# Layer 1's last gate: where the final norm's roots and scalings stand between the gate's units

## The chip, the cores and the metric

One core of a Trainium2 chip runs the kernel. The metric is the device time of one execution in microseconds (us). Engines go by their short names: PE (TensorE), DVE (VectorE), ACT (ScalarE), POOL (GpSimd), SP (SyncE, which issues most transfers).

## What is computed

A decoder trunk of two layers on 1024 tokens of 1024 features, all in float32. Each layer is a mixer (attention in layer 0, gated linear attention in layer 1), a squared-ReLU MLP and a gated input embedding. After them stands the final norm. The end of the reference is what the change is about:

```
def rmsnorm(x, g):
    y = xf * lax.rsqrt(jnp.mean(xf * xf, axis=-1, keepdims=True) + EPS)
    return (y * g.astype(jnp.float32)).astype(x.dtype)
...
        gate = jax.nn.sigmoid(rmsnorm(h, norm_ple[i]) @ w_ple_gate[i])
        h = h + gate * (p[i] @ w_ple_proj[i])
    return rmsnorm(h, norm_final)
```

## The kernel before, in words

Activations lie transposed: h is 8 tiles (feature blocks, number o) of 128 features by 1024 tokens. A product of float32 accuracy is three matmuls (L508 to L510) over parts "hi" and "lo" of both operands. An output tile of the gate product takes 8 contraction blocks, so 24 matmuls.

The last gate of layer 1 does tiles 0 to 3 in halves of 512 tokens each. Tiles 4 to 7 are kept for the end ("late", LATE = 4) and are walked **by groups of tokens** instead: GROUPS_LATE is 512, 256 and 256 tokens. A *late unit* k (0 to 11) is tile 4 + k % 4 of group k // 4. So units 0 to 3 are the 512-token group (group 0), 4 to 7 group 1, and 8 to 11 group 2. After unit 3, group 0 of h is complete, and its final norm can be made while the later groups are still in the gate.

Nothing schedules this: each engine has its own stream, written out by hand, and waits on semaphores. For one late unit k the work goes around four engines:

- PE (L894 to L905): waits until unit k - 2 has been taken out of its PSUM bank (unit_free), then does 24 matmuls. After units 5 and 9 stand the *late sums* of groups 0 and 1 in its stream (L886: ones times sumsq, the sum of squares over the features), and after unit 11 those of group 2. These have a second part for the last square, which POOL does not add (L890).
- DVE (L2231 to L2244): the *take* (L2235, zt = product times the gate norm's rstd), later the *multiplication* by the projected embedding (L2239) and the *addition* to h (L2240).
- ACT (late_gates, L1449): between take and multiplication the *sigmoid* (L1454), and after the addition the *square* (L1458). The *root* of a group is Ln (L1465) and Exp (L1467), which need another table of functions than the sigmoid; ln_exp_tables (L1092) loads it, and the next sigmoid loads its own again (a load on L1454).
- POOL (L1058 to L1063): adds the square to sumsq.

The *scalings* of the final norm (final, L2228) multiply h by gain and root on DVE. Those of group 0 (8 instructions of 512 tokens) stand in pairs behind the additions of units 7 to 10 (table SCALED). Those of groups 1 and 2 (16 of 256 tokens) stand behind everything. SP writes h out two tiles at a time once both are scaled (L499): 12 writes.

Group 0's root stands behind the square of unit 6, the roots of groups 1 and 2 together behind the square of unit 11.

Of the kernel before, what the change touches and what calls it, by code (L numbers as in the profile page):

```python
# [27 lines left out]
ACT = mybir.ActivationFunctionType  # L28
# [4 lines left out]
D = 1024  # L33
SEQ = 1024
KT = D // P
# [30 lines left out]
LATE = 4  # L66
GROUPS_LATE = [(0, HALF), (HALF, HALF // 2), (HALF + HALF // 2, HALF // 2)]
LATE_UNITS = LATE * len(GROUPS_LATE)
FIRST_LATE = PANELS - LATE
LATE_SQUARES = 16 * 6 + 2 * (KT - LATE)  # L70

SCALED = {7: (0, 1), 8: (2, 3), 9: (4, 5), 10: (6, 7)}


def late_tile(k):

    return (KT - LATE + k % LATE,) + GROUPS_LATE[k // LATE]
# [141 lines left out]
def build_trunk(nc, x_t, p_t, panels, pairs, gains, b_f, lam_vec, g_sub, w_gk, b_gk, g_on, out_t):  # L219
# [3 lines left out]
    with ctx:  # L223
# [13 lines left out]
        def sb(name, shape, dt=F32):  # L237
            return ctx.enter_context(nc.sbuf_tensor(name, shape, dt))

        def sem(name):  # L240
            return ctx.enter_context(nc.semaphore(name))
# [34 lines left out]
        h, prob = m["h"], m["prob"]  # L276
# [6 lines left out]
        rstd = sb("rstd", [P, SEQ])  # L283
# [5 lines left out]
        zt, zs, cm, q1_rest = m["zt"], m["zs"], m["cm"], m["q1_rest"]  # L289
# [29 lines left out]
        gemm_ps = ctx.enter_context(nc.psum_tensor("gemm_ps", [P, 2, HALF], F32))  # L319
# [7 lines left out]
        unit_ready, unit_free = sem("unit_ready"), sem("unit_free")  # L327
        x_hi_ready, x_lo_ready = sem("x_hi_ready"), sem("x_lo_ready")
        sq_ready, sq_added = sem("sq_ready"), sem("sq_added")
        norm_sum, norm_ms, norm_root = sem("norm_sum"), sem("norm_ms"), sem("norm_root")  # L330
# [21 lines left out]
        sig_ready, h_ready, o_gated = sem("sig_ready"), sem("h_ready"), sem("o_gated")  # L352
# [50 lines left out]
        def late_hi(k):  # L403
            return a_hi[:, k]

        def late_lo(k):
            return a_hi[:, LATE + k]

        def late_bank(n):
            return s_ps[:, n // 2, n % 2 * HALF:n % 2 * HALF + GROUPS_LATE[n][1]]  # L410
# [94 lines left out]
        def _(pe):  # L505
# [242 lines left out]
            def rest_of_layer(layer):  # L748
# [4 lines left out]
                def folded_pair(c, q):  # L753
                    pair = PAIRS * folded_chunk(layer, c) + q
                    read = 6 * (pair - 1)
                    for j, (_, _, bank, start) in enumerate(FOLD):
                        pe.wait_ge(blk_lo_ready, BLOCKS * pair + j + 1)
                        if j == 0 and pair:
                            pe.wait_ge(fold_read, read + 2)
                        if j == 1 and pair:  # L760
                            pe.wait_ge(fold_read, read + 5)
                        if j == 2:
                            pe.wait_ge(m1_ready, pair + 1)
                        if j == 4 and pair:
                            pe.wait_ge(fold_read, read + 6)
                        if j == 5:
                            pe.wait_ge(fold_read, read + 6 + 1)
                        if j == 6:
                            pe.wait_ge(fold_read, read + 6 + 4)
                        for kk in range(2):  # L770
                            if q == 0 and (j == 0 or kk == 1):
                                pe.wait_ge(hid_lo_ready, hid_base(layer, c) + BLOCKS * kk + j + 1)
                            last = product(BANK[bank], blk(whi, layer, j)[:, kk], blk(wlo, layer, j)[:, kk],
                                           hid_hi[:, j, kk], hid_lo[:, j, kk], start and kk == 0, kk == 1)
                        last.then_inc(fold_done, 1)
# [118 lines left out]
            for k in range(LATE_UNITS):  # L894
                _, c, size = late_tile(k)
                pe.wait_ge(w_lo_ready, FIRST_LATE + k % LATE + 1)
                pe.wait_ge(unit_free, 2 * FIRST_LATE + k - 1)
                for kk in range(KT):
                    w = slice(kk * P, (kk + 1) * P)
                    last = product(gemm_ps[:, k % 2, 0:size], late_hi(k % LATE)[:, w], late_lo(k % LATE)[:, w],  # L900
                                   b_hi[:, kk, c:c + size], b_lo[:, kk, c:c + size], kk == 0, kk == KT - 1)
                last.then_inc(unit_ready, 1)
                if k % LATE == 1 and k > LATE:
                    late_sums(k // LATE - 1)
# [162 lines left out]
        def _(act):  # L1067
            steps = Chain(act, a_step)
            A = nc.scalar.activation
            eps = colc[:, EPSC:EPSC + 1]  # L1070
# [20 lines left out]
            def ln_exp_tables():  # L1091
                nc.scalar.preload_act_table_set("natural_log_exp_and_others")  # L1092
# [350 lines left out]
            def late_w_hi(k):  # L1443
                n = FIRST_LATE + k
                act.wait_ge(w_loaded[n % 2], 16 * (n // 2 + 1))
                act.wait_ge(unit_ready, 2 * (PLAN[1]["ple"] + 4))
                A(late_hi(k), wraw[:, n % 2].rearrange("p k m -> p (k m)"), ACT.Copy).then_inc(w_hi_ready, 1)

            def late_gates():  # L1449
                for k in range(LATE_UNITS):  # L1450
                    o, c, size = late_tile(k)
                    act.wait_ge(unit_free, 2 * FIRST_LATE + k + 1)
                    act.wait_ge(sq_added, LATE_SQUARES + k - 1)
                    A(zs[:, k % 2, 0:size], zt[:, k % 2, 0:size], ACT.Sigmoid).then_inc(sig_ready, 1)  # L1454
                    if k + 2 < LATE:
                        late_w_hi(k + 2)
                    act.wait_ge(h_ready, 16 + 2 * (KT - LATE) + k + 1)
                    A(zs[:, k % 2, 0:size], h[:, o, c:c + size], ACT.Square).then_inc(sq_ready, 1)  # L1458
                    if k == LATE + 2 or k == LATE_UNITS - 1:
                        ln_exp_tables()  # L1460
                        for n in (0,) if k == LATE + 2 else range(1, len(GROUPS_LATE)):
                            c, size = GROUPS_LATE[n]
                            r = rstd[:, c:c + size]
                            act.wait_ge(norm_sum, 2 * 6 + n + 1)
                            A(r, late_bank(n), ACT.Ln, scale=1.0 / D, bias=eps).then_inc(norm_ms, 1)  # L1465
                            act.wait_ge(norm_ms, 2 * 6 + n + 1)
                            A(r, r, ACT.Exp, scale=-0.5).then_inc(norm_root, 1)  # L1467


            act.dma_start(h[:, 0, half_cols(0)], x_t[0, :, half_cols(0)]).then_inc(x_first, 16)  # L1470
# [50 lines left out]
            for half in range(2):  # L1521
# [6 lines left out]
                if half == 0:  # L1528
                    w_hi(Idx(st["heads"] + 25))
            rest_of_layer(1)  # L1530
            late_gates()


        @block.vector
        def _(dve):
            steps = Chain(dve, v_step)
            V = nc.vector
# [363 lines left out]
            def late_w_lo(k):  # L1901
                n = FIRST_LATE + k
                dve.wait_ge(w_hi_ready, n + 1)
                V.tensor_tensor(late_lo(k), wraw[:, n % 2].rearrange("p k m -> p (k m)"), late_hi(k),
                                ALU.subtract).then_inc(w_lo_ready, 1)
# [317 lines left out]
            def final(n, tiles):  # L2223
                c, size = GROUPS_LATE[n]
                dve.wait_ge(norm_root, 2 * 6 + n + 1)
                for o in tiles:
                    out = h[:, o, c:c + size]
                    V.scalar_tensor_tensor(out, out, gcol[:, 6 * KT + o:6 * KT + o + 1], rstd[:, c:c + size],  # L2228
                                           ALU.mult, ALU.mult).then_inc(final_ready, 1)

            for k in range(LATE_UNITS):  # L2231
                o, c, size = late_tile(k)
                z, out = zt[:, k % 2, 0:size], h[:, o, c:c + size]
                dve.wait_ge(unit_ready, 2 * FIRST_LATE + k + 1)
                V.tensor_tensor(z, gemm_ps[:, k % 2, 0:size], rstd[:, c:c + size], ALU.mult).then_inc(unit_free, 1)  # L2235
                if k + 2 < LATE:
                    late_w_lo(k + 2)
                dve.wait_ge(sig_ready, SIG_GATE1 + 2 * (KT - LATE) + k + 1)
                steps.link(V.tensor_tensor(z, zs[:, k % 2, 0:size], pp[:, o, c:c + size], ALU.mult))  # L2239
                V.tensor_tensor(out, out, z, ALU.add).then_inc(h_ready, 1)  # L2240
                if k in SCALED:
                    final(0, SCALED[k])
            for n in range(1, len(GROUPS_LATE)):
                final(n, range(KT))  # L2244

# [78 lines left out]
```

## Time and profile before

| | |
|---|---|
| time, median of 3 runs | 2670.74 us (2670.69 to 2671.97) |
| the profiled execution's own time | 2668.54 us |
| its span in the profile | 2666.9 us |
| PE busy | 2600.9 us (98%) |
| DVE busy | 1697.1 us (64%) |
| ACT busy | 1055.3 us (40%) |
| POOL busy | 774.6 us (29%) |

The profile is of one execution. Start times in its rows are microseconds from the start of the span, and the time of the execution is the span and 1.6 us around it. Matmuls are pipelined, so a row of 0.28 us stands for a shorter step from one matmul to the next. The late units are the last 60 us of the span.

### The profile page before, as it was taken

Reading aid. Unit: us, or ns where it says so; the run is one execution under the profiler, and the core shown is the slowest. Engines: PE = TensorE matmul, PEld = TensorE weight load, DVE = VectorE, ACT = ScalarE, POOL = GpSimd, SP = SyncE. Lnnn points to the kernel's source line nnn. Section 1 sums busy time; section 2 is a strip of 40 time slices with the busy share of each in tenths; the row PEclk is TensorE's granted clock in tenths of the full one; section 3 lists DMA queues with packets and bytes.
Section 4 is the critical chain, followed back from the end, with each engine's and each line's share of the span. In section 5 each row is a group of like instructions: output and inputs, shape, how many; then the busy total and the mean of one; then the engine's idle time right before and its main releaser. Section 6 shows DMA issues by size and latency. Waiting matters only on the chain.

```text
span 2666.9 us, 33291 instructions
## 1 busy us (share of the span) xinstructions
PE 2600.9 (98%) x12328; PEld 2155.4 (81%) x12328; DVE 1697.1 (64%) x2472; ACT 1055.3 (40%) x1770; POOL 774.6 (29%) x666
## 2 busy tenths in 40 slices
PE   7999999899999999999999999989999999999997
PEld 6788888788888888888878888878888888888886
DVE  7677555645666766675665657664567766667555
ACT  6555433433333333334442333353333333333433
POOL 2000000023555555543120000002355554554211
PEclk9999999999999999999999999999999999999998
DMA  3000000121111111111221111012111111111122
GB/s 132 30 25 28 29 24 24 56 79 40 56 56 56 48 48 52 59 55 60 83 95 40 32 32 31 24 59 84 41 63 54 50 48 48 56 56 56 48 79 71
DMA packets 40621, 140.52 MB, mean 53 GB/s; under 512 B 4448, under 2 KB 6512, under 8 KB 40480
## 3 DMA queue, kind: packets, MB, share of 16 engines
q1 hardware_dynamic: 37536, 128.73, 15.2%
q0 software_dynamic: 2224, 7.54, 0.8%
q10 hardware_dynamic: 720, 2.36, 0.2%
q8 instruction: 90, 1.47, 0.2%
q14 instruction: 51, 0.42, 0.1%
HBM read 129.70 MB, written 8.91 MB: 52 GB/s over the span
## 4 chain that ended last, share of the span: by engine, by line
PE 72%; issue 16%; DVE 6%; ACT 4%; DMA 1%; POOL 0%; DVEq 0%; ACTq 0%; SPq 0%; POOLq 0%
PE gemm_ps L508 15%; PE gemm_ps L510 14%; PE gemm_ps L509 14%; PE s_ps L508 8%; PE s_ps L510 7%; PE s_ps L509 7%; PE to_ps L509 1%; PE to_ps L510 1%; PE to_ps L508 1%; PE to_ps L614 1%; ACT prob L1164 1%; DVE wlo L1543 1%; ACT whi L1078 1%; DVE h L2228 0%; DVE prob L1665 0%
## 5 line engine op out<-in xcount | busy, mean ns | idle before, releaser
L508 PE MATMUL gemm_ps<-b_hi,whi 128*128 128x512 f32 x1216 | 474.7, 390 | 0.0
L510 PE MATMUL gemm_ps<-b_hi,wlo 128*128 128x512 f32 x1216 | 473.1, 389 | 0.0
L509 PE MATMUL gemm_ps<-b_lo,whi 128*128 128x512 f32 x1216 | 473.0, 389 | 0.0
L508 PE MATMUL gemm_ps<-a_hi,whi 128*128 128x512 f32 x1024 | 424.9, 415 | 20.9 <-DVE a_lo L1552 10.9
L510 PE MATMUL gemm_ps<-a_hi,wlo 128*128 128x512 f32 x1024 | 403.0, 394 | 0.0
L509 PE MATMUL gemm_ps<-a_lo,whi 128*128 128x512 f32 x1024 | 401.8, 392 | 0.0
L508 PE MATMUL s_ps<-hid_hi,whi 128*128 128x512 f32 x784 | 305.0, 389 | 0.0
L509 PE MATMUL s_ps<-hid_lo,whi 128*128 128x512 f32 x784 | 305.0, 389 | 0.0
L510 PE MATMUL s_ps<-hid_hi,wlo 128*128 128x512 f32 x784 | 305.0, 389 | 0.0
L1543 DVE TENSOR_TENSOR wlo<-wraw,whi 128x1024 fp32r<-128x1024 f32 x158 | 215.1, 1361 | 131.7 <-ACT whi L1078 131.1
L509 PEld LDWEIGHTS gemm_ps<-b_lo,whi 128*128 128x128 f32 x1216 | 228.3, 188 | 48.2 <-issue 1.0
L508 PEld LDWEIGHTS gemm_ps<-b_hi,whi 128*128 128x128 f32 x1216 | 228.3, 188 | 48.2 <-issue 1.0
L510 PEld LDWEIGHTS gemm_ps<-b_hi,wlo 128*128 128x128 f32 x1216 | 228.3, 188 | 47.3
L508 PEld LDWEIGHTS gemm_ps<-a_hi,whi 128*128 128x128 f32 x1024 | 194.4, 190 | 61.8 <-issue 20.7
L1078 ACT ACTIVATE whi<-wraw 128x1024 fp32r<-128x1024 f32 x158 | 166.2, 1052 | 186.3 <-PE s_ps L510 92.5
L1017 POOL TENSOR_TENSOR h<-h,u 128x512 f32<-128x512 f32 x112 | 183.8, 1641 | 190.3 <-DVE u L1978 190.3
L1012 POOL TENSOR_TENSOR hid_raw<-hid_raw 128x512 f32<-128x512 f32 x112 | 162.9, 1455 | 238.5 <-ACT hid_raw L1313 234.5
L1928 DVE SCALAR_TENSOR_TENSOR zt<-gemm_ps,rstd 128x512 f32<-128x512 f32 x128 | 88.1, 688 | 222.3 <-PE gemm_ps L510 214.2
L510 PEld LDWEIGHTS gemm_ps<-a_hi,wlo 128*128 128x128 f32 x1024 | 193.5, 189 | 43.1
L509 PEld LDWEIGHTS gemm_ps<-a_lo,whi 128*128 128x128 f32 x1024 | 194.5, 190 | 32.5 <-issue 1.4
L943 POOL COPY sumsq<-zs 128x512 f32<-128x512 f32 x12 | 10.6, 887 | 676.9 <-ACT zs L1089 676.9
L1962 DVE TENSOR_TENSOR h<-s_ps,h 128x512 f32<-128x512 f32 x224 | 154.4, 689 | 68.9 <-PE s_ps L510 67.3
(286 smaller groups left out, 4569.9 us busy)
## 6 DMA issues: line engine op xcount, KB each, us to landing
wraw<-panels SPq DMA_DIRECT2D x162, 512.0 KB, 3.5
wraw<-pairs SPq DMA_DIRECT2D x56, 512.0 KB, 3.5
h<-x_t SPq DMA_DIRECT2D x11, 512.0 KB, 5.4
h_spill<-h POOLq DMA_DIRECT2D x8, 512.0 KB, 3.1
h<-h_spill SPq DMA_DIRECT2D x8, 512.0 KB, 4.7
h<-x_t ACTq DMA_DIRECT2D x4, 512.0 KB, 11.7
p_raw<-p_t POOLq DMA_DIRECT2D x2, 1024.0 KB, 5.5
out_t<-h SPq DMA_DIRECT2D x4, 512.0 KB, 2.8
```

Source lines behind the costliest of these rows:

```text
L508: nc.tensor.matmul(out, hi_w, hi_x, start=start, stop=False, skip_group_check=True)
L509: nc.tensor.matmul(out, hi_w, lo_x, start=False, stop=False, skip_group_check=True)
L510: return nc.tensor.matmul(out, lo_w, hi_x, start=False, stop=stop, skip_group_check=True)
L614: last = nc.tensor.transpose(turned(i, g, diff)[:, (j - 4 * g) * P:(j - 4 * g + 1) * P], prob[:, 1 if diff else i % 2, j * P:(j + 1) * P], ...
L943: nc.gpsimd.tensor_copy(sumsq[:, half], zs[:, half]).then_inc(sq_added, 1)
L1012: nc.gpsimd.tensor_tensor(out, in0, in1, op).then_inc(x_sums_ready, 1)
L1017: nc.gpsimd.tensor_tensor(out, out, u, ALU.add).then_inc(fold_added, 1)
L1078: A(whi[:, p.parity], wraw[:, p.parity], ACT.Copy).then_inc(w_hi_ready, 1)
L1164: A(prob[:, pair, 0:n], s_ps[:, pair, 0:n], ACT.Exp, bias=colc[:, NEG + c:NEG + c + 1], accum_out=colc[:, L + c:L + c + 1]).then_inc(exp_r ...
L1543: V.tensor_tensor(wlo[:, p.parity], wraw[:, p.parity], whi[:, p.parity], ALU.subtract).then_inc(w_lo_ready, 1)
L1928: V.scalar_tensor_tensor(zt[:, half], bank(half), 0.0, rstd[:, half_cols(half)], ALU.max, ALU.mult).then_inc(unit_free, 1)
L1962: V.tensor_tensor(out, BANK[FOLD[j][2]], out, ALU.add).then_inc(fold_read, 1)
```

## The change

- ROOTED, a new table, puts a group's root behind one square: group 0 behind unit 5's (before: unit 6's), group 1 behind unit 9's (before: unit 11's), group 2 behind unit 11's.
- SCALED spreads group 0's eight scalings over units 6 to 11 as 1, 2, 1, 1, 2, 1, and they now stand between a unit's take and its multiplication (before: behind its addition).
- Units 10 and 11 are interleaved: on ACT sigmoid, sigmoid, square, square; on DVE take, scalings, take, scaling, and then both multiplications and additions.
- A take from unit 2 on also waits for the addition of unit k - 2, an instruction of the same engine further up.

```diff
 FIRST_LATE = PANELS - LATE
 LATE_SQUARES = 16 * 6 + 2 * (KT - LATE)
 
-SCALED = {7: (0, 1), 8: (2, 3), 9: (4, 5), 10: (6, 7)}
+SCALED = {6: (0,), 7: (1, 2), 8: (3,), 9: (4,), 10: (5, 6), 11: (7,)}
+
+ROOTED = {5: 0, 9: 1, 11: 2}
 
 
 def late_tile(k):
@@ -1447,24 +1449,38 @@
                 A(late_hi(k), wraw[:, n % 2].rearrange("p k m -> p (k m)"), ACT.Copy).then_inc(w_hi_ready, 1)
 
             def late_gates():
-                for k in range(LATE_UNITS):
-                    o, c, size = late_tile(k)
+                def gate(k):
+                    size = late_tile(k)[2]
                     act.wait_ge(unit_free, 2 * FIRST_LATE + k + 1)
                     act.wait_ge(sq_added, LATE_SQUARES + k - 1)
                     A(zs[:, k % 2, 0:size], zt[:, k % 2, 0:size], ACT.Sigmoid).then_inc(sig_ready, 1)
+
+                def square(k):
+                    o, c, size = late_tile(k)
+                    act.wait_ge(h_ready, 16 + 2 * (KT - LATE) + k + 1)
+                    A(zs[:, k % 2, 0:size], h[:, o, c:c + size], ACT.Square).then_inc(sq_ready, 1)
+
+                def root(n):
+                    c, size = GROUPS_LATE[n]
+                    r = rstd[:, c:c + size]
+                    ln_exp_tables()
+                    act.wait_ge(norm_sum, 2 * 6 + n + 1)
+                    A(r, late_bank(n), ACT.Ln, scale=1.0 / D, bias=eps).then_inc(norm_ms, 1)
+                    act.wait_ge(norm_ms, 2 * 6 + n + 1)
+                    A(r, r, ACT.Exp, scale=-0.5).then_inc(norm_root, 1)
+
+                for k in range(LATE_UNITS - 2):
+                    gate(k)
                     if k + 2 < LATE:
                         late_w_hi(k + 2)
-                    act.wait_ge(h_ready, 16 + 2 * (KT - LATE) + k + 1)
-                    A(zs[:, k % 2, 0:size], h[:, o, c:c + size], ACT.Square).then_inc(sq_ready, 1)
-                    if k == LATE + 2 or k == LATE_UNITS - 1:
-                        ln_exp_tables()
-                        for n in (0,) if k == LATE + 2 else range(1, len(GROUPS_LATE)):
-                            c, size = GROUPS_LATE[n]
-                            r = rstd[:, c:c + size]
-                            act.wait_ge(norm_sum, 2 * 6 + n + 1)
-                            A(r, late_bank(n), ACT.Ln, scale=1.0 / D, bias=eps).then_inc(norm_ms, 1)
-                            act.wait_ge(norm_ms, 2 * 6 + n + 1)
-                            A(r, r, ACT.Exp, scale=-0.5).then_inc(norm_root, 1)
+                    square(k)
+                    if k in ROOTED:
+                        root(ROOTED[k])
+                for k in (LATE_UNITS - 2, LATE_UNITS - 1):
+                    gate(k)
+                for k in (LATE_UNITS - 2, LATE_UNITS - 1):
+                    square(k)
+                root(ROOTED[LATE_UNITS - 1])
 
 
             act.dma_start(h[:, 0, half_cols(0)], x_t[0, :, half_cols(0)]).then_inc(x_first, 16)
@@ -2228,18 +2244,31 @@
                     V.scalar_tensor_tensor(out, out, gcol[:, 6 * KT + o:6 * KT + o + 1], rstd[:, c:c + size],
                                            ALU.mult, ALU.mult).then_inc(final_ready, 1)
 
-            for k in range(LATE_UNITS):
+            def take(k):
+                _, c, size = late_tile(k)
+                dve.wait_ge(unit_ready, 2 * FIRST_LATE + k + 1)
+                if k > 1:
+                    dve.wait_ge(h_ready, 16 + 2 * (KT - LATE) + k - 1)
+                V.tensor_tensor(zt[:, k % 2, 0:size], gemm_ps[:, k % 2, 0:size], rstd[:, c:c + size],
+                                ALU.mult).then_inc(unit_free, 1)
+                if k + 2 < LATE:
+                    late_w_lo(k + 2)
+                if k in SCALED:
+                    final(0, SCALED[k])
+
+            def add_gated(k):
                 o, c, size = late_tile(k)
                 z, out = zt[:, k % 2, 0:size], h[:, o, c:c + size]
-                dve.wait_ge(unit_ready, 2 * FIRST_LATE + k + 1)
-                V.tensor_tensor(z, gemm_ps[:, k % 2, 0:size], rstd[:, c:c + size], ALU.mult).then_inc(unit_free, 1)
-                if k + 2 < LATE:
-                    late_w_lo(k + 2)
                 dve.wait_ge(sig_ready, SIG_GATE1 + 2 * (KT - LATE) + k + 1)
                 steps.link(V.tensor_tensor(z, zs[:, k % 2, 0:size], pp[:, o, c:c + size], ALU.mult))
                 V.tensor_tensor(out, out, z, ALU.add).then_inc(h_ready, 1)
-                if k in SCALED:
-                    final(0, SCALED[k])
+
+            for k in range(LATE_UNITS):
+                take(k)
+                if k < LATE_UNITS - 2:
+                    add_gated(k)
+            for k in (LATE_UNITS - 2, LATE_UNITS - 1):
+                add_gated(k)
             for n in range(1, len(GROUPS_LATE)):
                 final(n, range(KT))
```

What this moves, engine by engine. First ACT, from the sigmoid of unit 5 to the square of unit 7. A sigmoid reads zt and a square reads h; rstd is where a root goes. Before:

```order
L1454 ACTIVATE zs<-zt 128x256
L1458 ACTIVATE zs<-h 128x256
L1454 ACTIVATE zs<-zt 128x256
L1458 ACTIVATE zs<-h 128x256
L1092 ACT_TABLE_LOAD
L1465 ACTIVATE rstd<-s_ps,colc 128x512
L1467 ACTIVATE rstd<-rstd 128x512
L1454 ACT_TABLE_LOAD
L1454 ACTIVATE zs<-zt 128x256
L1458 ACTIVATE zs<-h 128x256
```

And now:

```order
L1456 ACTIVATE zs<-zt 128x256
L1461 ACTIVATE zs<-h 128x256
L1094 ACT_TABLE_LOAD
L1468 ACTIVATE rstd<-s_ps,colc 128x512
L1470 ACTIVATE rstd<-rstd 128x512
L1456 ACT_TABLE_LOAD
L1456 ACTIVATE zs<-zt 128x256
L1461 ACTIVATE zs<-h 128x256
L1456 ACTIVATE zs<-zt 128x256
L1461 ACTIVATE zs<-h 128x256
```

Group 0's root with its two table loads moved ahead of unit 6's sigmoid and square.

Second, ACT from the sigmoid of unit 10 to the end. Before:

```order
L1454 ACTIVATE zs<-zt 128x256
L1458 ACTIVATE zs<-h 128x256
L1454 ACTIVATE zs<-zt 128x256
L1458 ACTIVATE zs<-h 128x256
L1092 ACT_TABLE_LOAD
L1465 ACTIVATE rstd<-s_ps,colc 128x256
L1467 ACTIVATE rstd<-rstd 128x256
L1465 ACTIVATE rstd<-s_ps,colc 128x256
L1467 ACTIVATE rstd<-rstd 128x256
```

And now, from the load in front of group 1's root:

```order
L1094 ACT_TABLE_LOAD
L1468 ACTIVATE rstd<-s_ps,colc 128x256
L1470 ACTIVATE rstd<-rstd 128x256
L1456 ACT_TABLE_LOAD
L1456 ACTIVATE zs<-zt 128x256 x2
L1461 ACTIVATE zs<-h 128x256 x2
L1094 ACT_TABLE_LOAD
L1468 ACTIVATE rstd<-s_ps,colc 128x256
L1470 ACTIVATE rstd<-rstd 128x256
```

Group 1's root moved ahead of both last sigmoids, and two table loads were added.

Third, DVE from the take of unit 10 to the end. Before:

```order
L2235 TENSOR_TENSOR zt<-gemm_ps,rstd 128x256
L2239 TENSOR_TENSOR zt<-zs,pp 128x256
L2240 TENSOR_TENSOR h<-h,zt 128x256
L2228 SCALAR_TENSOR_TENSOR h<-h,gcol,rstd 128x512 x2
L2235 TENSOR_TENSOR zt<-gemm_ps,rstd 128x256
L2239 TENSOR_TENSOR zt<-zs,pp 128x256
L2240 TENSOR_TENSOR h<-h,zt 128x256
L2228 SCALAR_TENSOR_TENSOR h<-h,gcol,rstd 128x256 x16
```

And now:

```order
L2252 TENSOR_TENSOR zt<-gemm_ps,rstd 128x256
L2244 SCALAR_TENSOR_TENSOR h<-h,gcol,rstd 128x512 x2
L2252 TENSOR_TENSOR zt<-gemm_ps,rstd 128x256
L2244 SCALAR_TENSOR_TENSOR h<-h,gcol,rstd 128x512
L2263 TENSOR_TENSOR zt<-zs,pp 128x256
L2264 TENSOR_TENSOR h<-h,zt 128x256
L2263 TENSOR_TENSOR zt<-zs,pp 128x256
L2264 TENSOR_TENSOR h<-h,zt 128x256
L2244 SCALAR_TENSOR_TENSOR h<-h,gcol,rstd 128x256 x16
```

The take of unit 11 no longer stands behind unit 10's multiplication and addition, and the scalings fill the place between takes and multiplications.

## Rows read from the trace of the kernel before

**Rows 1.** The page, first part: busy time, share of the span, instructions.
```profile
PE 2600.9 (98%) x12328; PEld 2155.4 (81%) x12328; DVE 1697.1 (64%) x2472; ACT 1055.3 (40%) x1770; POOL 774.6 (29%) x666
```

**Rows 2.** Busy time by windows: length, engines, granted PE clock, DMA share, GB/s.
```profile
2650.00:2660.00 10.00, 2.51 (x5) 1.00 (x4) 6.25 (x14) 4.62 (x9) 0.72 (x1) 0.65 0.30 114
```

**Rows 3.** Timeline of DVE: start, length, operation, [idle before it <- releaser].
```profile
2633.60 0.42 DVE L2235 TENSOR_TENSOR zt<-gemm_ps,rstd 128x256 f32<-128x256 f32 x1 [1.90 <-PE gemm_ps L510]
...
2636.48 0.42 DVE L2235 TENSOR_TENSOR zt<-gemm_ps,rstd 128x256 f32<-128x256 f32 x1 [1.09 <-PE gemm_ps L510]
2640.27 0.43 DVE L2239 TENSOR_TENSOR zt<-zs,pp 128x256 f32<-128x256 f32 x1 [3.37 <-ACT zs L1454]
2640.73 0.43 DVE L2240 TENSOR_TENSOR h<-h,zt 128x256 f32<-128x256 f32 x1
2641.07 1.89 DVE L2228 SCALAR_TENSOR_TENSOR h<-h,gcol,rstd 128x512 f32<-128x512 f32 x2
2642.89 0.41 DVE L2235 TENSOR_TENSOR zt<-gemm_ps,rstd 128x256 f32<-128x256 f32 x1
...
2653.42 0.41 DVE L2235 TENSOR_TENSOR zt<-gemm_ps,rstd 128x256 f32<-128x256 f32 x1
...
2657.91 6.42 DVE L2228 SCALAR_TENSOR_TENSOR h<-h,gcol,rstd 128x256 f32<-128x256 f32 x16 [2.72 <-ACT rstd L1467]
```

**Rows 4.** Timeline of ACT, squares, roots and table loads.
```profile
2631.73 0.42 ACT L1458 ACTIVATE zs<-h 128x256 f32<-128x256 f32 x1 [0.98 <-DVE h L2240]
...
2635.42 0.42 ACT L1458 ACTIVATE zs<-h 128x256 f32<-128x256 f32 x1 [0.95 <-DVE h L2240]
2635.86 1.28 ACT L1092 ACT_TABLE_LOAD   x1
2637.15 0.69 ACT L1465 ACTIVATE rstd<-s_ps,colc 128x512 f32<-128x512 f32 x1
...
2638.53 1.28 ACT L1454 ACT_TABLE_LOAD   x1
2639.82 0.42 ACT L1454 ACTIVATE zs<-zt 128x256 f32<-128x256 f32 x1
2641.19 0.42 ACT L1458 ACTIVATE zs<-h 128x256 f32<-128x256 f32 x1 [0.95 <-DVE h L2240]
...
2656.96 0.47 ACT L1465 ACTIVATE rstd<-s_ps,colc 128x256 f32<-128x256 f32 x1
2657.47 0.42 ACT L1467 ACTIVATE rstd<-rstd 128x256 f32<-128x256 f32 x1
```

**Rows 5.** Timeline of PE: unit 9's last matmul, late sums, first ones of units 10, 11.
```profile
2641.92 0.28 PE L510 MATMUL gemm_ps<-b_hi,a_hi 128*128 128x256 f32 x1
2642.47 0.70 PE L886 MATMUL s_ps<-sumsq,ones 128*128 128x256 f32 x2 [0.28 <-POOL sumsq L1063]
2643.44 0.36 PE L508 MATMUL gemm_ps<-b_hi,a_hi 128*128 128x256 f32 x1 [0.27 <-DVE zt L2235]
...
2646.96 0.36 PE L508 MATMUL gemm_ps<-b_hi,a_hi 128*128 128x256 f32 x1 [0.41 <-DVE zt L2235]
...
2653.00 1.22 PE L886 MATMUL s_ps<-sumsq,ones 128*128 128x256 f32 x2 [2.94 <-POOL sumsq L1063]
2655.70 1.22 PE L890 MATMUL s_ps<-zs,ones 128*128 128x256 f32 x2 [1.47 <-ACT zs L1458]
```

**Rows 6.** Timeline of POOL, the addition of unit 7's square.
```profile
2641.68 0.73 POOL L1063 TENSOR_TENSOR sumsq<-sumsq,zs 128x256 f32<-128x256 f32 x1 [5.03 <-ACT zs L1458]
```

**Rows 7.** Timeline of layer 0's MLP: a POOL addition beside a DVE instruction.
```profile
1231.77 0.73 DVE L1552 SCALAR_TENSOR_TENSOR b_lo<-h,gcol,b_hi 128x512 fp32r<-128x512 f32 x1
...
1232.03 1.64 POOL L946 TENSOR_TENSOR sumsq<-sumsq,zs 128x512 f32<-128x512 f32 x1 [3.12 <-ACT zs L1089]
...
1233.63 1.29 POOL L946 TENSOR_TENSOR sumsq<-sumsq,zs 128x512 f32<-128x512 f32 x1
```

**Rows 8.** The 12 writes of the output: from issue to landing.
```profile
DMA to landing us min/median/max: 2.2/2.2/2.8
```

## Prediction

> **What bounds the kernel now.** The busy times come first [rows 1]: PE is busy for 98% of the span, so before the last stage nothing but PE's own work matters, and the change touches none of it. The place to look is where PE stops being the bound. The windows show it [rows 2]: from 2650 to 2660 PE works 2.51 us of 10, at a mean granted clock of 0.65, while DVE works 6.25. So I read that stage engine by engine.
>
> DVE's timeline [rows 3] shows three gaps. It sits idle for 3.37 us before unit 7's multiplication, waiting for ACT's sigmoid. From 2640.73 on it is saturated: addition, two scalings (1.89 us), take, and the takes slip behind PE. The take of unit 11 stands at 2653.42, though its matmuls began at 2646.96 [rows 5] and are 24 steps of 0.12 us. Then comes another idle stretch, 2.72 us, before the 16 last scalings, which take 6.42 us and end at 2664.33, 2.57 us before the span's end. ACT [rows 4] explains the first gap: from unit 6's square at 2635.42 to unit 7's sigmoid at 2639.82 are 4.40 us, two table loads of 1.28 us with group 0's Ln and Exp between them. PE [rows 5] pays a little for it: 0.28 us for POOL's addition ahead of the sums, then 0.27 and 0.41 us for takes.
>
> The path that ends the kernel is thus ACT's root of group 0, DVE's saturated stretch, the serial tail of unit 11 (take, sigmoid, multiplication, addition, square, load, Ln, Exp), the 16 scalings, and the last write. All of it is within the change's reach but the last two.
>
> **The change, step by step.** I build the new schedule from the same rows, times in us of the span.
>
> Unit 6's take stays at 2633.60 [rows 3]. Group 0's root now starts behind unit 5's square, which starts at 2631.73. With the measured 4.40 us, unit 6's sigmoid starts at 2636.13, where the take alone would have allowed 2634.04: a loss of 2.1 us here, covered for 0.7 us by one scaling. That scaling can start when Exp ends, 2638.53 - 2635.42 = 3.11 us after the square: 2634.84. Multiplication 6: 2636.58 (0.45 us behind the sigmoid, as 2639.82 to 2640.27). Addition 6: 2637.04. Take 7 is then free to go at 2637.40 (0.34 us in the rows from addition to next instruction; I take 0.36). It was at 2636.48, but PE's unit 9, which waits for it, starts only when unit 8 ends near 2639.2, so PE loses nothing. From here two scalings hide unit 7's sigmoid, and DVE no longer idles.
>
> **Scalings beside POOL.** The rows show what two of them cost: the same form of instruction alone takes 0.73 us [rows 7], a pair should take 1.4, and the pair at 2641.07 takes 1.89 while POOL adds from 2641.68 to 2642.41 [rows 3, 6]. DVE loses 0.5 us per overlap. POOL can lose too: it takes 1.64 us where it starts 0.26 us behind a DVE instruction, against 1.29 us [rows 7]. The Trainium skill, "SBUF — State Buffer", section on the two sides of SBUF, says the same of a DVE instruction with two SBUF inputs and a POOL one: the first to start holds the pair, the other waits in full.
>
> I therefore let the first one in go on and hold the other. Scalings 7: 2637.76 to 2639.57. Multiplication 7 at 2639.57 (before 2640.27), addition 7 at 2640.03, take 8 at 2640.39 (before 2642.89). Unit 7's square starts 0.46 us behind the addition, POOL's addition 0.49 us behind the square (2641.19 to 2641.68, rows 4 and 6): 2640.98. A scaling started 0.2 us earlier holds it up by 0.35, so it ends at 2642.09 instead of 2642.41.
>
> **PE.** Unit 9's last matmul starts at 2641.92, unchanged; the sums of group 1 follow at 2642.15 (before 2642.47) and, their two matmuls being 0.42 us of steps (0.70 less 0.28), unit 10 at 2642.6 (before 2643.44), unit 11 after 24 steps of 0.12 us at 2645.5 (before 2646.96). Neither waits for a take: 8 and 9 are past by 2640.8 and 2643.1. PE gives back 1.5 us, and this alone is what a change of its waits could give. A unit can be taken 24 steps and some 0.2 us after its start (take 7 plus two units of 2.88 us gives 2642.24, that is 0.32 us behind the start of unit 9's last matmul): take 10 at 2645.7, **take 11 at 2648.55, 4.9 us earlier** than 2653.42.
>
> **Group 1's root.** Unit 9's take comes at 2642.7, its addition near 2644.6, its square at 2645.07. Load 2645.51, Ln 2646.80, Exp 2647.31 (0.51 us as 2656.96 to 2657.47), second load 2647.75, sigmoid 10 at 2649.04. DVE meanwhile does take 10, two scalings, take 11 and the last scaling, which ends at 2649.6. The product of sigmoid 10 can start at 2649.5, so the root lies beside DVE's work with 0.1 us to spare. If that cover is gone, its lateness goes straight to the end.
>
> **Tail.** Multiplications and additions of 10 and 11, four steps of 0.45, 0.36, 0.46 and 0.34 us: 2649.6 to 2651.2. Then group 1's scalings start at once, since their root is long there (before: 2657.91, behind take 11 by 4.49 us, now by 2.65). Meanwhile square 10 at 2650.51, POOL's last addition 2651.0 to 2651.9 with the same 0.5 us collision on DVE, sums of group 2 at 2651.97. PE's clock is low by then, as the rows show: the same two matmuls take 1.22 us where they took 0.70 [rows 5], at the lower level of 1.2 GHz. The two parts follow each other, 0.86 us of steps and 1.26 us: Ln at 2654.1, Exp 2654.6, group 2's scalings may start at 2655.04. The load in front of that Ln, from 2651.8 to 2653.05, is hidden by the sums. Group 1's eight scalings, 0.40 us each plus 0.5, are through at 2654.9, so 0.1 us is lost, and the last eight end at 2655.04 + 3.25 = **2658.3**, against 2664.33.
>
> **Writes.** Each lands 2.2 us after its issue [rows 8] and the last eight follow DVE's pace as now; the 2.57 us behind the last scaling stay. Group 0's writes are issued earlier and more spread. The added wait of a take is for an addition that has at least one unit's work behind it; it names the same engine and costs nothing that I can read; nobody but DVE's own queue is behind it.
>
> **Sum.** 2664.33 - 2658.3 = **6.0 us**. The profiled execution took 2668.54, so 2662.5; it lies 2.2 us under the median of the runs, and the median becomes 2670.74 - 6.0 = **2664.7 us**. Bounds: with no collision at all between DVE and POOL the gain is 6.4 us. With the two parts of group 2's sums one after the other (1.22 + 1.26 us, 0.36 more) and 0.1 us more on each of the five links from take 7 to the sums, it is 5.2. The middle is taken because both kinds of collision have a row.
>
> **A rule against it.** The rows have a load at 1.28 us with Ln starting 1.29 us behind it [rows 4]. The change goes from three loads to five. The Trainium skill, "ScalarE: Activation LUTs", section on what a table load costs, puts 1.38 us of draining on top of 1283 ns for every switch, and its rule in the section on table sets is to do all work of one set before switching. By that figure four loads ahead of sigmoid 10 would take 5.5 us more than by the rows, and the gain would be 0.5 us. This case's trace has no such draining.
>
> **Rivals.**
> 1. *The links are dearer.* Take 7, its square, POOL and the sums stand in a row with no slack, and sigmoid 10 with 0.1. If POOL's additions or ACT's switch come 1 us later in one of the two, the gain is 4 to 5.2 us: 2665.5 to 2666.8. For it: several collisions that I place to a tenth. Against: each was priced already. Chance 0.14.
> 2. *Alternating loads stall ACT.* Each of the four loads ahead of sigmoid 10 would stretch. Two push unit 7 and with it PE's sums, all four push sigmoid 10, and the end moves by four times the stretch. At about 1.4 us more a load (to 2.7) the time is 2670.2, no change; from 1.5 us on the change loses, and at 4 us a load it stands at 2670.74 - 6.0 + 4 x 2.7 = 2675.5. For it: nothing in the trace. Against: all three loads lasted 1.28 us, and the pair of 4.40 us contains no room for more. Chance of a wash 0.03, of slower 0.02.
> 3. *Only PE's part comes.* If the interleaved tail gives nothing, because the sums of group 2 or Exp of group 1 hold the scalings back by as much, 1.5 us are left: 2669.2. Against: group 1's Exp ends at 2647.7, 3.5 us before it is wanted. Chance 0.03.
>
> **Numbers.** The forecast, with a gain of 5.2 to 6.4 us, has 0.78. One fifth of a per cent is 5.3 us, about what a measurement of this kernel can tell from no change; the forecast stands only 0.7 us past it, so a tenth of its chance falls short by scatter of the runs (they spread over 1.3 us). That gives 0.70 for faster, 0.28 for within, 0.02 for slower. The range takes the forecast's bounds, half of rival 1 and that scatter: 2662.8 to 2667.4.
>
> **What would show it.** Unit 6's sigmoid near 2636.1; no idle time of DVE over 0.6 us between there and unit 10's take; no wait of PE over 0.3 us ahead of units 10 and 11; take 11 near 2648.6; sigmoid 10 near 2649.0; sixteen scalings from 2651.2 to 2658.3 with at most a short hole in the middle; five loads of 1.28 us. A DVE gap in front of multiplication 10 would make rival 1 or 2 right; a hole of over 1 us between the two groups of scalings, rival 3.

## The result

| | before | changed |
|---|---|---|
| median of 10 runs each | 2670.44 us | 2661.08 us |
| lowest to highest | 2664.36 to 2671.97 | 2659.39 to 2664.40 |
| ratio, 95% interval | | 0.997 (0.996 to 0.9979) |
| span of the profiled execution | 2666.9 us | 2660.4 us |
| the same, from the first matmul of the late units on | 65.6 us | 59.3 us |

The changed kernel is faster, by 0.30% (0.21 to 0.40%). The forecast was 2664.7 us in a range from 2662.8 to 2667.4, so the sign and the mechanism came as forecast, and the median lies 1.7 us under the range. The late units begin 65.6 us before the end of the span, where the text ahead of the prediction gave the last 60.

The profile of the changed kernel first, DVE from the take of unit 6 on (timeline: start, length, operation, idle before it and what ended it; L2252 take, L2244 scaling, L2263 multiplication, L2264 addition). It answers to [rows 3].

```profile
2633.40 0.42 DVE L2252 TENSOR_TENSOR zt<-gemm_ps,rstd 128x256 f32<-128x256 f32 x1 [1.91 <-PE gemm_ps L512]
2634.64 0.75 DVE L2244 SCALAR_TENSOR_TENSOR h<-h,gcol,rstd 128x512 f32<-128x512 f32 x1 [0.82 <-ACT rstd L1470]
2636.37 0.43 DVE L2263 TENSOR_TENSOR zt<-zs,pp 128x256 f32<-128x256 f32 x1 [0.98 <-ACT zs L1456]
...
2637.51 1.89 DVE L2244 SCALAR_TENSOR_TENSOR h<-h,gcol,rstd 128x512 f32<-128x512 f32 x2
2639.32 0.41 DVE L2263 TENSOR_TENSOR zt<-zs,pp 128x256 f32<-128x256 f32 x1
...
2640.11 0.42 DVE L2252 TENSOR_TENSOR zt<-gemm_ps,rstd 128x256 f32<-128x256 f32 x1
2640.44 0.74 DVE L2244 SCALAR_TENSOR_TENSOR h<-h,gcol,rstd 128x512 f32<-128x512 f32 x1
2641.10 0.96 DVE L2263 TENSOR_TENSOR zt<-zs,pp 128x256 f32<-128x256 f32 x1
...
2645.44 0.42 DVE L2252 TENSOR_TENSOR zt<-gemm_ps,rstd 128x256 f32<-128x256 f32 x1 [0.58 <-PE gemm_ps L512]
2645.78 1.56 DVE L2244 SCALAR_TENSOR_TENSOR h<-h,gcol,rstd 128x512 f32<-128x512 f32 x2
2648.31 0.42 DVE L2252 TENSOR_TENSOR zt<-gemm_ps,rstd 128x256 f32<-128x256 f32 x1 [0.98 <-PE gemm_ps L512]
2648.66 0.74 DVE L2244 SCALAR_TENSOR_TENSOR h<-h,gcol,rstd 128x512 f32<-128x512 f32 x1
2649.31 0.42 DVE L2263 TENSOR_TENSOR zt<-zs,pp 128x256 f32<-128x256 f32 x1
...
2650.91 6.88 DVE L2244 SCALAR_TENSOR_TENSOR h<-h,gcol,rstd 128x256 f32<-128x256 f32 x16
```

The two long waits of DVE for ACT (3.37 and 2.72 us) are gone. Two shorter ones stand around the first scaling (0.82 and 0.98 us), and what remains before takes 10 and 11 is a wait for PE. The 16 scalings run without a hole and are 0.46 us longer than before (6.88 for 6.42), the collision with POOL's last addition; in e3 and e5, where that addition is over before they start, they take 6.42 us again.

ACT's timeline, from the square of unit 9 (answers to [rows 4]):

```profile
2644.89 0.42 ACT L1461 ACTIVATE zs<-h 128x256 f32<-128x256 f32 x1 [1.58 <-DVE h L2264]
2645.33 1.28 ACT L1094 ACT_TABLE_LOAD   x1
2646.62 0.47 ACT L1468 ACTIVATE rstd<-s_ps,colc 128x256 f32<-128x256 f32 x1
2647.13 0.42 ACT L1470 ACTIVATE rstd<-rstd 128x256 f32<-128x256 f32 x1
2647.56 1.28 ACT L1456 ACT_TABLE_LOAD   x1
2648.86 0.72 ACT L1456 ACTIVATE zs<-zt 128x256 f32<-128x256 f32 x2
...
2651.46 1.28 ACT L1094 ACT_TABLE_LOAD   x1
2652.98 0.47 ACT L1468 ACTIVATE rstd<-s_ps,colc 128x256 f32<-128x256 f32 x1 [0.24 <-PE s_ps L892]
```

All five loads take 1.28 us. Behind the first four, the next instruction starts 1.29 or 1.30 us after the load's start, so four alternating loads cost nothing beyond themselves. Behind the fifth, Ln waits another 0.24 us for PE's sums. PE (answers to [rows 5]) and POOL (to [rows 6]):

```profile
2641.84 0.70 PE L888 MATMUL s_ps<-sumsq,ones 128*128 128x256 f32 x2
...
2651.62 0.70 PE L888 MATMUL s_ps<-sumsq,ones 128*128 128x256 f32 x2 [3.35 <-POOL sumsq L1065]
2652.16 0.79 PE L892 MATMUL s_ps<-zs,ones 128*128 128x256 f32 x2
```

```profile
2640.72 1.06 POOL L1065 TENSOR_TENSOR sumsq<-sumsq,zs 128x256 f32<-128x256 f32 x1 [1.88 <-ACT zs L1461]
```

The sums of group 1 follow the last matmul of unit 9 at once. POOL's addition takes 1.06 us beside a scaling (0.73 before), and the multiplication behind that scaling 0.96 us instead of 0.42: both engines pay, one after the other. Of the sums of group 2, the first two matmuls ran at the full clock here (0.70 us) and the last two in part at the lower one (0.79).

### The profile page after: what moved, and what is told of

Read it like the earlier page. It is cut to its first block, busy times and chain, and to the rows that moved or that the text cites. A ratio compares the mean times of both kernels' runs of the same rounds, so it can differ in the third digit from the quotient of the medians.

```text
span 2660.4 us, 33303 instructions
## 1 busy us (share of the span) xinstructions
PE 2600.2 (98%) x12328; PEld 2156.0 (81%) x12328; DVE 1696.9 (64%) x2472; ACT 1057.7 (40%) x1772; POOL 776.7 (29%) x666
## 4 chain that ended last, share of the span: by engine, by line
PE 75%; issue 15%; DVE 5%; ACT 3%; DMA 1%; POOL 0%; DVEq 0%; SPq 0%; POOLq 0%; ACTq 0%
PE gemm_ps L510 15%; PE gemm_ps L512 15%; PE gemm_ps L511 15%; PE s_ps L510 8%; PE s_ps L511 7%; PE s_ps L512 7%; PE to_ps L511 1%; PE to_ps L512 1%; PE to_ps L510 1%; PE to_ps L616 1%; ACT prob L1166 1%; DVE wlo L1559 1%; ACT whi L1080 1%; DVE prob L1681 0%; ACT prob L1188 0%
## 5 line engine op out<-in xcount | busy, mean ns | idle before, releaser
L510 PEld LDWEIGHTS gemm_ps<-a_hi,whi 128*128 128x128 f32 x1024 | 194.9, 190 | 60.4 <-issue 20.3
```

What stands on the lines that cost most here:

```text
L510: nc.tensor.matmul(out, hi_w, hi_x, start=start, stop=False, skip_group_check=True)
```

## The experiments

All distances below are from the first matmul of the late units (unit 0, about 2600 us) to the end of the span. This leaves out whatever happened to an execution before the changed code starts.

**Two theories for the surplus.** The medians differ by 9.4 us, the profiled spans by 6.5, the stage itself by 6.3. Theory A: the stage is all there is, and the rest is scatter of executions. Theory B: the change also shortens something outside it.

**e1, e9: the kernel before against itself.**

> The kernel before, unchanged, against itself. Theory A (the change is worth some 6.3 us, all of it after 2630 us of the span; the rest of the 9.4 us between the two medians is scatter of executions, from stretches at the lower clock that come more or less often): ratio 1.000 within 0.001, and single executions that lie up to 7 us apart, the longer ones with the lower mean clock. Theory B (the change shortens something beyond the stage I read): this kernel's executions agree within 2 us where they run side by side.

> The kernel before against itself once more, for its scatter. Theory A: the executions spread over 6 to 8 us again, those of one mean clock closer together, ratio 1.000 within 0.001; its profile measures 65.6 to 65.7 us from the first matmul of the late units to the end of the span, like the two others of this kernel, however many stretches at the lower clock lie ahead.

Ratios 1.0002 (0.9993 to 1.0011), both times. The 11 runs of e1 go from 2663.7 to 2671.4 us, those of e9 from 2665.6 to 2672.3. For 90 executions of the kernel before, the mean granted clock is on record too: the 22 with 0.997 took 2665.3 us in the mean, the 27 with 0.994 took 2670.4. Here is the first late matmul in the profile of e1 (before it stood at 2601.28):

```profile
2597.50 0.39 PE L508 MATMUL gemm_ps<-b_hi,a_hi 128*128 128x512 f32 x1
```

The same program reached the same point 3.8 us earlier. Windows of 10 us show where, first the kernel before, then e1 (length, PE busy with its instructions, granted PE clock, DMA share, GB/s):

```profile
476.00:486.00 10.00, 7.24 (x27) 0.83 0.00 0
517.00:527.00 10.00, 8.48 (x30) 0.83 0.61 212
1384.00:1394.00 10.00, 9.41 (x30) 0.83 0.17 52
1745.00:1755.00 10.00, 7.97 (x40) 0.83 0.01 2
```

```profile
476.00:486.00 10.00, 7.25 (x38) 1.00 0.00 0
517.00:527.00 10.00, 9.70 (x43) 1.00 0.60 220
1384.00:1394.00 10.00, 10.00 (x46) 1.00 0.17 52
1745.00:1755.00 10.00, 9.93 (x59) 0.86 0.01 2
```

A mean clock of 0.83 over 10 us is a third of those 10 us at the lower level, 1.2 instead of 2.4 GHz. In the profile before, four such stretches lie ahead of the late units, in e1 one. In the first window PE is busy for 7.2 us in either execution, and the clock falls in one and not in the other. From the late units to the end, e1 takes 65.7 us and e9 65.7, the kernel before 65.6: the stage is the same to 0.1 us. e9's expectation had 65.6 to 65.7.

**e2, e10: the changed kernel again.**

> The changed kernel once more. Theory A: ratio near 0.9976 (6.0 to 6.8 us less than the kernel before on the same chip), last scaling ends near 2657.8 less whatever the stretches at the lower clock upstream add or save. Theory B: 8 to 9 us less again (0.9967), with the surplus of 2 to 3 us in every profile ahead of 2600 us of the span.

> The changed kernel a third time. Theory A (6.3 us in the last stage, the rest is which executions were drawn): 59.3 us from the first matmul of the late units to the end; a ratio whose interval holds 0.9976, and a median anywhere between 2659.5 and 2664. Theory B (the change also makes the stretches at the lower clock rarer upstream): a median under 2661.5 for the third time and a ratio under 0.9972.

| | runs | median us | ratio, 95% interval | late units to end |
|---|---|---|---|---|
| first | 10 | 2661.08 | 0.997 (0.996 to 0.9979) | 59.3 us |
| e2 | 6 | 2660.07 | 0.9973 (0.996 to 0.9986) | 59.3 us |
| e10 | 11 | 2662.80 | 0.9976 (0.9967 to 0.9985) | 59.3 us |

The first late matmul of each, the same instruction in three executions (first, e2, e10):

```profile
2601.06 0.39 PE L510 MATMUL gemm_ps<-b_hi,a_hi 128*128 128x512 f32 x1
```

```profile
2602.17 0.39 PE L510 MATMUL gemm_ps<-b_hi,a_hi 128*128 128x512 f32 x1
```

```profile
2602.47 0.39 PE L510 MATMUL gemm_ps<-b_hi,a_hi 128*128 128x512 f32 x1
```

Nothing is saved before this point (2601.28 in the kernel before), and the distance to the end repeats to 0.1 us. Theory B wanted a ratio under 0.9972 and a median under 2661.5 again, and e10 has neither, though the interval of its ratio still reaches down to 0.9967. The profiles speak against B more plainly: no surplus stands ahead of the late units in any of the three, e2's included. Pooled, the 100 runs of the kernel before have a mean of 2668.6 us and a median of 2669.2, the 27 of the changed kernel 2661.7 and 2662.1. The means differ by 6.8 us; with scatters of 2.4 us each this is uncertain by 0.5 us (2.4 over the root of 27, and of 100), so 6.3 fits.

**e3: group 0's part alone.**

```diff
-ROOTED = {5: 0, 9: 1, 11: 2}
+ROOTED = {5: (0,), 11: (1, 2)}
...
                 take(k)
-                if k < LATE_UNITS - 2:
-                    add_gated(k)
+                add_gated(k)
```

ACT's units 10 and 11 are in series too.

> Only group 0's root ahead and its scalings between take and multiplication; units 10 and 11 one after the other, and the roots of groups 1 and 2 together at the end, as before. Theory by the steps of the prediction: take 11 still near 2648.4; the 16 last scalings start behind the Exp of group 1 near 2653.2 and end near 2659.6, a gain of 4.7 us (before 2664.33). Rival (the gain comes from the interleaved tail): a gain of 1.5 to 3 us.

Late units to end: 61.3 us, 4.3 less than before; ratio 0.9986 (0.9977 to 0.9995). The expectation was 4.7. Its timeline on DVE, the last scaling of group 0 and the 16 of the tail:

```profile
2651.25 1.27 DVE L2239 SCALAR_TENSOR_TENSOR h<-h,gcol,rstd 128x512 f32<-128x512 f32 x1
...
2656.03 6.42 DVE L2239 SCALAR_TENSOR_TENSOR h<-h,gcol,rstd 128x256 f32<-128x256 f32 x16 [2.72 <-ACT rstd L1470]
```

In series, POOL's addition of unit 10 falls on that scaling (1.27 us for 0.74), which I had not counted. The 2.72 us wait for group 1's root is back exactly as before. So about two thirds of the 6.3 us are group 0's part, and the tail's part is 2.0.

**e4: units 10 and 11 in series, group 1's root kept early** (ROOTED = {5: (0,), 9: (1,), 11: (2,)}, and take and add_gated as in e3).

> The changed kernel with units 10 and 11 one after the other; group 1's root stays behind unit 9's square. By the steps: sigmoid 10 near 2648.9, multiplication 10 at 2649.4, take 11 only at 2650.2, the 16 scalings from 2652.1 on without a hole, end near 2658.9: a gain of 5.5 us, 1.1 less than the changed kernel. Rival (interleaving gives nothing, since DVE has the same instructions to do): end within 0.2 us of 2657.8.

60.3 us, 5.3 less than before (expected 5.5) and 1.0 more than the changed kernel; ratio 0.9981 (0.9971 to 0.999). DVE sits idle for sigmoid 10, and take 11 stands behind it:

```profile
2652.00 0.42 DVE L2258 TENSOR_TENSOR zt<-zs,pp 128x256 f32<-128x256 f32 x1 [1.98 <-ACT zs L1456]
2652.46 0.43 DVE L2259 TENSOR_TENSOR h<-h,zt 128x256 f32<-128x256 f32 x1
2652.80 0.42 DVE L2247 TENSOR_TENSOR zt<-gemm_ps,rstd 128x256 f32<-128x256 f32 x1
```

**e5: group 1's root back at the end.**

```diff
-ROOTED = {5: 0, 9: 1, 11: 2}
+ROOTED = {5: 0, 11: 2}
...
-                root(ROOTED[LATE_UNITS - 1])
+                root(1)
+                root(2)
```

> The changed kernel with group 1's root back at the end, next to group 2's. By the steps: sigmoid 10 near 2646.1 but its product still waits for the last scaling of group 0; additions end at 2651; squares, load to 2652.8, Ln and Exp of group 1 to 2653.8; the 16 scalings from there, end near 2660.2: a gain of 4.1 us. Rival (the two added table loads cost what the earlier root gives): end within 0.3 us of 2657.8.

61.6 us, 4.0 less than before (expected 4.1) and 2.3 more than the changed kernel; ratio 0.998 (0.997 to 0.9989). The early root is worth 2.3 us. It costs one table load more than here (five against four, since both roots at the end load the table once each), and its loads lie beside DVE's scalings. In e5 the wait is back in front of the tail:

```profile
2650.87 0.42 DVE L2265 TENSOR_TENSOR h<-h,zt 128x256 f32<-128x256 f32 x1
2654.02 6.42 DVE L2245 SCALAR_TENSOR_TENSOR h<-h,gcol,rstd 128x256 f32<-128x256 f32 x16 [2.72 <-ACT rstd L1470]
```

Together e3 to e5 show that the two halves of the tail need each other. Measured from e3, which has neither, the early root alone gives 1.0 us of the 2.0 (e4) and leaves DVE idle for 1.98 us; the interleaving alone gives nothing and costs 0.3 us (e5), with DVE idle for 2.72.

**e6: scalings of units 6 to 9 behind the additions again.**

```diff
-                if k in SCALED:
+                if k in SCALED and k >= LATE_UNITS - 2:
                     final(0, SCALED[k])
...
                     add_gated(k)
+                    if k in SCALED:
+                        final(0, SCALED[k])
```

> The changed kernel with the scalings of units 6 to 9 back behind the addition; those of units 10 and 11 stay. By the steps: each scaling no longer covers a sigmoid, takes 8 and 9 slip to 2641.6 and 2644.3, PE does not wait for them, group 1's root and with it sigmoid 10 come 1.1 us later; end near 2658.9, a gain of 4.9 to 5.5 us. Rival (only the order of roots matters): end within 0.2 us of 2657.8.

60.2 us: 5.5 less than before, 0.8 more than the changed kernel; ratio 0.9972 (0.9959 to 0.9984), which can't tell it from the changed kernel, while the stage can. DVE waits 0.48 us for a sigmoid at units 7, 8 and 9, and its take of unit 8 stands 1.3 us later (7.98 us behind the take of unit 6, for 6.71 in the changed kernel). That gain is at the upper end of what was expected. PE does not wait for the later takes; the loss comes in through group 1's root and sigmoid 10, which stand 0.7 us later. The rest is a short wait inside the tail, for group 2's root, with PE's clock at the lower level through its first sums:

```profile
2652.37 1.22 PE L888 MATMUL s_ps<-sumsq,ones 128*128 128x256 f32 x2 [4.13 <-POOL sumsq L1065]
```

```profile
2651.65 7.05 DVE L2244 SCALAR_TENSOR_TENSOR h<-h,gcol,rstd 128x256 f32<-128x256 f32 x16
```

**e7: group 0's root behind unit 6 again** (ROOTED = {6: 0, 9: 1, 11: 2}; SCALED starts {7: (0, 1, 2), 8: (3,), ...}).

> The changed kernel with group 0's root back behind unit 6's square; its first three scalings stand between unit 7's take and product. By the steps: unit 7's sigmoid at 2639.8 again, its product at 2640.6 or later (2639.3 in the changed kernel), POOL's addition of unit 7's square 1.0 to 1.3 us later, the sums hold PE's units 10 and 11 up by as much, end near 2658.9: a gain of 5.3 us. Rival (the place of this root is free, since PE's queue is ahead): end within 0.2 us of 2657.8.

60.4 us, 5.3 less than before (expected 5.3) and 1.0 more than the changed kernel; ratio 0.9976 (0.9965 to 0.9987). The cost comes in through PE's queue, as the prediction had it: the sums wait for POOL's addition and stand 1.0 us later than in the changed kernel (41.8 us from the first late matmul, against 40.8), and units 10 and 11 stand behind them.

```profile
2638.91 0.70 PE L888 MATMUL s_ps<-sumsq,ones 128*128 128x256 f32 x2 [0.85 <-POOL sumsq L1065]
```

Its first late matmul stands at 2597.14, with no stretch at the lower clock ahead of it; in e8 it stands at 2603.48 with six. The upstream code is the same in both.

**e8: one scaling of group 1 ahead of the last products.**

```diff
-... 10: (5, 6), 11: (7,)}
+... 10: (5, 6, 7)}
...
                 if k in SCALED:
                     final(0, SCALED[k])
+                if k == LATE_UNITS - 1:
+                    final(1, (0,))
```

The loop at the end leaves out tile 0 of group 1.

> The changed kernel with three scalings of group 0 between takes 10 and 11 (DVE sat idle for 0.98 us before take 11) and the first scaling of group 1 between take 11 and the product of unit 10. By the steps: sigmoid 10 still ends near 2649.3 and sets the products, one scaling of 0.40 us leaves the tail, and group 2's Exp at 2653.9 is early enough: end near 2657.4, 0.4 us less. Rival (the tail is set by group 2's root): no gain.

58.9 us, 0.4 less than the changed kernel, as expected; ratio to the kernel before 0.9973 (0.9961 to 0.9984). The tail has 15 scalings left:

```profile
2650.73 0.42 DVE L2252 TENSOR_TENSOR zt<-gemm_ps,rstd 128x256 f32<-128x256 f32 x1 [0.32 <-PE gemm_ps L512]
2651.07 0.47 DVE L2244 SCALAR_TENSOR_TENSOR h<-h,gcol,rstd 128x256 f32<-128x256 f32 x1
2651.73 0.43 DVE L2265 TENSOR_TENSOR zt<-zs,pp 128x256 f32<-128x256 f32 x1 [0.18 <-ACT zs L1456]
...
2653.33 6.49 DVE L2244 SCALAR_TENSOR_TENSOR h<-h,gcol,rstd 128x256 f32<-128x256 f32 x15
```

It is the shortest stage of all, but 0.4 us is seen in the profile alone; the run times can't show it.

## Why the prediction came out as it did

The schedule of the stage came out close to the rows. The profiled execution of the changed kernel reaches unit 6's take 0.2 us earlier, and with that added to its rows:

| step | predicted | rows of the changed kernel, + 0.2 |
|---|---|---|
| multiplication 7 | 2639.57 | 2639.5 |
| take 8 | 2640.39 | 2640.3 |
| sums of group 1 | 2642.15 | 2642.0 |
| take 10, take 11 | 2645.7, 2648.55 | 2645.6, 2648.5 |
| sigmoid 10 | 2649.04 | 2649.1 |
| multiplication 10 | 2649.6 | 2649.5 |
| first scaling of group 1 | 2651.2 | 2651.1 |
| end of the last scaling | 2658.3 | 2658.0 |

**Root and scalings of group 0.** Right: e7 and e6 put 1.0 and 0.8 us on the place of the root and on the place of the scalings, and e7 shows the path through POOL's addition and PE's sums.

**Group 1's root beside DVE's work, interleaved units.** Right: without the first the kernel loses 2.3 us (e5), without the second 1.0 us (e4), and without both 2.0 us (e3).

**Collisions of DVE and POOL.** Right in kind and size (1.06 us on POOL, 0.46 us in the tail); which instruction was held was right too. Two small slips of arithmetic in the prediction change nothing: POOL's addition of unit 7's square comes to 2642.06 by its own terms, not 2642.09, and rival 2 at 1.4 us more a load comes to 2670.3 us, not 2670.2.

**The sums of group 2.** Slightly off: I had PE's clock at the lower level for all of them, 2.12 us from the first sum to Ln, and so let group 2's scalings wait 0.1 us for their root. In e6 the clock was as low as that: its first two sums took 1.22 us, Ln came 2.11 us behind them, and the 16 scalings took 7.05 us with the wait in them. In the changed kernel the clock fell only during the sums (0.70 us for the first two in its first profile, 1.08 in e10), Ln came after 1.36 and 1.97 us, and no scaling waited. That it fell later was not foreseen, and it was small luck. This and roundings make the 6.0 us of the sum 6.3.

**The step that failed** is the last one of the sum, "the median becomes 2670.74 - 6.0", together with the term for scatter, "they spread over 1.3 us", that the range was drawn with. Three runs of the kernel before had spread over 1.3 us; a hundred spread over 8.6 (2663.7 to 2672.3), longer the more often PE's clock falls ahead of the stage. The miss of 3.6 us is then, in rounded parts: 1.6 because the three runs stood above the median of the hundred (2669.2), 1.0 because the changed kernel's ten stood under the median of its 27 (2662.1), 0.3 the stage, and 0.8 that the two pooled medians differ by more than the stage, which is within their scatter. That the changed kernel has fewer such stretches is not shown: its three profiles have five each ahead of the late units, those of the kernel before four, one and two. The prediction's other form of the sum, 2668.54 - 6.0 = 2662.5 for the profiled execution, came within 0.5 us of the changed kernel's profiled one (2662.0), because these two executions happen to have nearly as many such stretches; that closeness is luck. What decides whether the clock falls in a given execution stays open; it wasn't tried.

**Rivals.** None of them came. Rival 1 (dearer links) would have shown as a gap before multiplication 10; rival 2 (stalling loads) is out with loads of 1.28 us; rival 3 (the interleaved tail gives nothing) is out with e3, which has 2.0 us less gain than the changed kernel. Its price was off as well: without the tail's part 4.3 us are left (e3), and not PE's 1.5. The 1.38 us of draining that the Trainium skill, "ScalarE: Activation LUTs", section "What ACT_TABLE_LOAD costs", puts on top of every switch of table set did not occur here either, and the measurement decides: by that figure the gain would have been an estimated 0.5 us, and it was 6.3.

## What to carry to other kernels

Where a tail goes around several engines, write the new schedule out from the rows, one start time after the other, with every queue in it; here it met eight steps to 0.3 us. Work that nobody waits for yet (a scaling) belongs between the two halves of a round trip to another engine, and a table switch belongs where that work covers it. In the tail both together gave 2.0 us, the early switch alone 1.0 and the interleaving alone nothing. And before a range is drawn from a few runs, ask what differs between executions ahead of the changed code: a distance inside the trace, from a common instruction to the end, repeats to 0.1 us where the run times scatter by several.

## What the runs showed of the hardware

The granted clock falls to the lower level in some executions and not in others at the same place of the same program: around 476 to 486 us it was 0.83 in the kernel before and 1.00 in e1. Over all profiles, executions with none to six such stretches reached the late units between 2597.1 and 2603.8 us.

The clock after PE's last product is not fixed by the idle time either. The same sums, 2.94 and 2.93 us after PE's previous matmul, took 1.22 us in the kernel before and 0.70 us in e9:

```profile
2650.94 0.70 PE L886 MATMUL s_ps<-sumsq,ones 128*128 128x256 f32 x2 [2.93 <-POOL sumsq L1063]
```

The Trainium skill, "TensorE: Matmul & The Clock Gate", section "What's actually happening", calls the number of matmuls that a kernel runs at the lower clock at its start run-variable. That is the clock's rise; these two rows show its fall to vary as well.
